# Transformer layer on one core: cumulative gate sums added by small products from a resident tile, more gate tiles computed before decode, gate weights loaded by SyncE

## The chip, the cores and the metric

One core of one Trainium2 chip runs the whole program in one launch. The metric is the device time in microseconds (us). The engines are TensorE (PE; its weight loads are PEld), VectorE (DVE), ScalarE (ACT), GpSimd (POOL) and SyncE (SP), which here only issues DMAs. All data are float32.

## The reference, cut to what matters

One layer over a prompt of 256 tokens and over 8 decode sequences of 8 new tokens each, 320 token columns in all. Each decode sequence has 2048 past keys in 16 pages of 128.

```python
logf = log_sigmoid(ff + fox_f_bias)
cum = cumsum(lf_all, axis=1)                 # 8 fox heads, past and new keys
s = q @ k * scale + cum_q - cum_t            # fox: each key has a bias per head
p = softmax(where(k_pos <= q_pos, s, NEG_INF)); o_fox = p @ v
o_slc = attention over the 16 selected blocks of 64 keys (others NEG_INF), 2 key groups
o_win = attention over the last 512 keys;  o_cmp = attention over compressed keys
g_a, g_b = split(sigmoid(mg))                # mg = u @ W, 2 x 2048 columns: "the gates"
h = x + (g_a * (o_fox @ w_up_fox) + g_b * (o_nsa @ w_up_nsa)) @ w_out
y = h + mixture_of_experts(rms_norm(h))
```

What is touched by the change is, for the decode sequences, the bias `-cum` of each past key and head, the mask of selected blocks, and when and by whom the product for `mg` is fed.

## The kernel before

The program is a row of stages, each a `Block` in which every engine has its own instruction list; semaphores order them: compression of the past keys, projections, `prompt_stage` (from about 668 to 844 us), `decode_stage` (844 to 1362 us), merge, and the experts.

The product for `mg` is 32 tiles (`2 * KD`) of 128 output rows. A tile n needs a 1 MB weight block and 16 (`KD`) accumulating products of 128x128 weights with 320 columns. None of it depends on the attention, so it is used as filler: `fill` puts single products between the steps of the other work, wherever the tables say. `NP = 10` tiles are given to the prompt stage (`FILL`, L710: 64 products before the units, the other 96 spread over the 34 rounds of 3 places that the 32 prompt heads take), 22 to the decode stage (`UPTO` and `ENDS`, L717, from `SHARE`, L715). A tile that is done must be copied out of PSUM before its bank is used again: in the prompt stage two banks alternate (ACT copies, L975), in the decode stage there is one bank, 7 (DVE copies, L1431), and TensorE waits on `g_kept` before the next tile's first product (L1216). There are two buffers for decode weights, `gw[0]` and `gw[1]`.

Decode goes sequence by sequence (b), in nine steps: four score steps ("k", q = 0 to 3, each over a set of four pages of keys), "soft" (new keys, window, softmax) and four value steps ("v"). The page sets go through a ring of three buffers of 4 x 640 KB. SyncE issues every page load in order; before set n it waits until set n-3 was used (L1152), issues four page loads, and then does what belongs to the gate tiles that ended in a step listed in `ENDS`: wait for `g_kept`, store the tile. The loads of gate weights are GpSimd's (L1192 to 1196): it waits only for `g_done` of the tile before last.

```python
for n in range(NP + 1, 2 * KD):
    pool.wait_ge(m.g_done, n - 1)
    pool.dma_start(m.gw[n % 2], a["w_gate"][n, :, :] ...).then_inc(gate_in[n % 2], 16)
```

A score step (`scores`, L1226) is 12 products of a 128x32 weight tile (queries) with 512 key columns, four column groups j next to each other in the array, then 4 products (L1240) with a 72x32 weight tile and 512 columns of `selmask_all`. Its 72 rows hold both extra terms: rows 0 to 63 are `-cum` of (sequence, head), picked by a one in `extra`; rows 64 to 71 are the block pattern, with the mask of the selection in `extra`. `-cum` comes there from `ncum[:, page, b, head]` at the start of decode: 16 transposes (L1201), four PSUM copies, two on DVE (L1443) and two on ACT (L1362). `queries(b)` (L1389) fills `extra` for each sequence. The mask itself is made in the prompt stage: four products (L868) turn `rank`, DVE scales them (L1051).

A profile names an fp32 product twice: one logical product is two MATMUL records (704 records for the 352 products of L1217).

## Time and profile before

| | |
|---|---|
| Three runs | 2282.91, 2284.13, 2284.65 us, median 2284.13 |
| Profiled execution, its own time | 2282.91 us |
| Its span, first to last instruction | 2281.1 us |
| Mean granted TensorE clock | 0.934 |
| TensorE busy | 1997.1 us (88%) |
| HBM read and written | 702.38 and 39.59 MB |
| Stages | prompt 668 to 844 us, decode 844 to 1362 us |

1.8 us of the time lie around the span. A slice of the page is 57 us: the prompt stage is slices 12 to 15 and the decode stage 15 to 24, counted from 1. The chain that the page follows back from the last instruction reaches only to 1693 us, so it does not cover the two stages that the change touches; these are read from windows, timelines and waits.

### The profile page before, as it was taken

The page shows a single profiled execution, that of the slowest core. Times are in us where ns is not written, and L with a number is a line of the kernel's source. Part 1 is how long each engine was busy: PE and PEld are TensorE (multiplying, and loading weights), DVE is VectorE, ACT ScalarE, POOL GpSimd, SP SyncE. Part 2 cuts the span into 40 slices and gives each one's busy share as a digit, 9 for nine tenths or more (in the row PEclk, how much of TensorE's full clock was granted, in tenths as well). Part 3 has the DMA queues.
Part 4 walks back from the last instruction along what each step waited for, and adds up shares of the span by engine and source line. Part 5 has one row for each costly group of instructions (what it writes and reads, how often), then busy time and mean ns, then how long its engine had stood idle before and what let it go on. Part 6 is the DMA issues. An engine that isn't in the chain of part 4 may idle for free. (4 is left out here: it accounts for less than half of the span.)

```text
span 2281.1 us, 32026 instructions
## 1 busy us (share of the span) xinstructions
PE 1997.1 (88%) x12753; PEld 1213.7 (53%) x12753; DVE 537.3 (24%) x1127; ACT 235.3 (10%) x621; POOL 119.9 (5%) x138
## 2 busy tenths in 40 slices
PE   7999999999999998999999989999926777778673
PEld 7888677777766764554545557744412233223221
DVE  3545021232414551111111111100131111111112
ACT  0001111111111430000000011000100000000000
POOL 0000000000000000000000000000001121212111
PEclk8999999999999999999999999999967888889887
DMA  8563734332242329999999986423198999999998
GB/s 277 175 195 111 281 124 188 126 111 93 93 163 76 114 79 405 403 402 403 402 402 398 393 324 232 152 97 141 67 403 363 396 408 418 411 410 387 405 414 329
DMA packets 155646, 614.28 MB, mean 269 GB/s; under 512 B 31377, under 2 KB 72482, under 8 KB 120674
## 3 DMA queue, kind: packets, MB, share of 16 engines
q1 hardware_dynamic: 108530, 527.85, 58.9%
q0 software_dynamic: 28272, 67.09, 8.2%
q10 hardware_dynamic: 18696, 17.31, 2.6%
q8 instruction: 101, 1.65, 0.3%
q14 instruction: 47, 0.39, 0.0%
HBM read 702.38 MB, written 39.59 MB: 325 GB/s over the span
## 5 line engine op out<-in xcount | busy, mean ns | idle before, releaser
L515 PE MATMUL bank<-ut,wring 128*128 128x320 f32 x1408 | 385.3, 434 | 1.1 <-PEq L212 1.1
L515 PEld LDWEIGHTS bank<-ut,wring 128*128 128x128 f32 x1408 | 267.7, 191 | 111.9 <-issue 3.2
L1217 PE MATMUL bank<-ut,zt 128*128 128x320 f32 x704 | 213.1, 445 | 12.8 <-DVE zt L1431 12.8
L2142 PE MATMUL bank<-wdn,par 128*32 128x512 f32 x512 | 90.1, 838 | 111.0 <-issue 108.9
L1217 PEld LDWEIGHTS bank<-ut,zt 128*128 128x128 f32 x704 | 126.2, 189 | 96.5 <-issue 55.3
L2113 PE MATMUL bank<-wgu,arena 128*32 128x512 f32 x1024 | 118.3, 602 | 0.8 <-DVE arena L2193 0.8
L1599 PE MATMUL bank<-wring,arena 128*128 128x512 f32 x256 | 111.7, 594 | 1.6 <-DVE arena L1684 1.6
L678 DVE RECIPROCAL selmask<-selmask 128x320 f32<-128x320 f32 x30 | 64.5, 2149 | 201.1 <-ACT selmask L652 201.1
L827 PE MATMUL bank<-ut,wring 128*128 128x320 f32 x320 | 108.5, 451 | 0.5 <-DVE ncum L1067 0.5
L2142 PEld LDWEIGHTS bank<-wdn,par 128*32 128x32 f32 x512 | 18.5, 134 | 144.5 <-issue 141.9
L2214 DVE COPY arena<-bank 128x512 f32<-128x512 f32 x52 | 36.0, 692 | 233.0 <-PE bank L2142 230.2
L1448 DVE TENSOR_REDUCE wring<-bank 128x1 f32<-128x512 f32 x32 | 22.1, 692 | 274.2 <-PE bank L1240 274.2
L1599 PEld LDWEIGHTS bank<-wring,arena 128*128 128x128 f32 x256 | 48.0, 190 | 62.8 <-issue 60.6
L2113 PE MATMUL bank<-wgu_x,arena 128*32 128x512 f32 x640 | 79.5, 639 | 0.9 <-DVE arena L2193 0.9
L2113 PEld LDWEIGHTS bank<-wgu,arena 128*32 128x32 f32 x1024 | 35.9, 114 | 81.7 <-issue 80.5
L1560 PE MATMUL bank<-zt,wring 128*128 128x320 f32 x256 | 73.8, 442 | 5.8 <-DMA wring<-in_w_merge 5.8
L1195 POOL DMA_DIRECT2D zt<-in_w_gate x21 | 18.6, 888 | 1052.3 <-POOLq L729 600.4
L1235 PE MATMUL bank<-arena,wring 128*32 128x512 f32 x504 | 60.1, 611 | 13.7 <-DMA arena<-in_kv_k 12.1
L1560 PE MATMUL bank<-onsa,wring 128*128 128x320 f32 x256 | 71.5, 432 | 0.0
L2124 PEld LDWEIGHTS bank<-stack,arena 128*128 128x128 f32 x416 | 51.2, 194 | 34.4 <-issue 34.4
L827 PEld LDWEIGHTS bank<-ut,wring 128*128 128x128 f32 x320 | 56.9, 196 | 18.0 <-issue 7.4
L2092 PE MATMUL bank<-cst,arena 128*128 128x128 f32 x208 | 35.1, 316 | 33.6 <-DMA arena<-u_tok,tok_at 17.5
(416 smaller groups left out, 2231.1 us busy)
## 6 DMA issues: line engine op xcount, KB each, us to landing
wgu<-in_w_gu SPq DMA_DIRECT2D x128, 1024.0 KB, 15.6
wdn<-in_w_dn SPq DMA_DIRECT2D x32, 2048.0 KB, 24.5
arena<-in_kv_v SPq DMA_DIRECT2D x88, 640.0 KB, 14.9
arena<-in_kv_k SPq DMA_DIRECT2D x84, 640.0 KB, 11.3
wring<-in_w_proj SPq DMA_DIRECT2D x44, 1024.0 KB, 4.8
wring<-in_w_merge SPq DMA_DIRECT2D x32, 1024.0 KB, 4.8
wring<-in_kv_k SPq DMA_DIRECT2D x44, 640.0 KB, 11.3
wring<-in_kv_v SPq DMA_DIRECT2D x40, 640.0 KB, 14.2
```

Of the source, the lines that this page charges most:

```text
L515: last = nc.tensor.matmul(m.bank[:, 2 + s % 2, 0:T], m.wring[:, s, k * P:(k + 1) * P], m.ut[:, k, :], start=(k == 0), stop=(k == KD - 1))
L678: step(nc.vector.reciprocal(rn[:, q, :], rn[:, q, :]))
L827: last = nc.tensor.matmul(m.bank[:, 6 + n % 2, 0:T], m.wring[:, n % 3, k * P:(k + 1) * P], m.ut[:, k, :], start=(k == 0), stop=(k == KD - 1))
L1217: last = nc.tensor.matmul(m.bank[:, 7, 0:T], m.gw[n % 2][:, k // 2, k % 2 * P:(k % 2 + 1) * P], m.ut[:, k, :], start=(k == 0), stop=(k == ...
L1235: nc.tensor.matmul(m.bank[rows(j), q, :], qp[:, b % 2, 96 * j + 32 * e:96 * j + 32 * e + 32], k[:, :, h * P:(h + 1) * P], start=(e == 0), ...
L1560: last = nc.tensor.matmul(m.bank[:, 2 * (j % 2) + k // FH, 0:T], m.wring[:, j % SLOTS, k * P:(k + 1) * P], src, start=(k % FH == 0), stop= ...
L1599: last = nc.tensor.matmul(m.bank[:, OB[half][2 * b + c], :], mix[:, k, b * P:(b + 1) * P], m.wring[:, n % SLOTS, i * 1024 + c * 512:i * 10 ...
L2092: last = nc.tensor.transpose(m.bank[:, 2 + kg % 2, j * P:(j + 1) * P], e.xg[:, k * P:(k + 1) * P], m.c("ident"))
L2113: last = nc.tensor.matmul(m.bank[q * TW:(q + 1) * TW, i % 2, :], u[:, k, lo:lo + TW], w[:, k, :], start=(k < 4), stop=(k >= KD - 4))
L2124: last = nc.tensor.matmul(m.bank[:, 4 + i % 2, f * TW:(f + 1) * TW], e.part[:, f * P:(f + 1) * P], e.stack[:, :], start=True, stop=True)
L2142: last = nc.tensor.matmul(m.bank[j * TW:(j + 1) * TW, 6 + i % 2, :], e.hid[:, i % 2, f * TW:(f + 1) * TW], w[:, f, cols:cols + 512], start ...
L2214: nc.vector.tensor_copy(e.yt[j % NY], m.bank[:, 6 + j % 2, :]).then_inc(y_ready, 1)
```

## The change

Four things change.

- `NP` goes from 10 to 14 and `SHARE` from 5 and 4 to 4 and 3: 64 of the 512 filler products move from the decode stage to the prompt stage, one from each score and value step. "first" to "past" in `FILL` stay as they are, so in the prompt stage all 64 go to the places between the heads.
- `-cum` no longer goes through `selmask_all`. `ncum` is laid out by sequence, turned in place by 8 transposes of 128x128 and two DVE copies, so that `ncum[:, b]` has a row for each (page, head). Each score step adds it by 16 products of a 128x16 weight tile (`spread`, the identity with each column eight times) with the 128 columns of `ncum[:, b]`. ACT has no part in it any more.
- The mask product keeps its 4 products with 512 columns, now with 33 rows (all blocks, `blockof`), and its weights `maskq` are made once in the prompt stage: one transpose of `rank`, a copy, four `tensor_scalar`, and a `memset` of `maskq` near the stage's start. `queries` no longer fills `extra`.
- Gate weights of decode are loaded by SyncE, in line with the page loads: tile 15 behind the second page set, tile n+2 in `gates`, ahead of tile n's store. GpSimd's list is gone.

```diff
-NP = 10
+NP = 14
...
-SHARE = {"k": 5, "soft": 7, "v": 4}
+SHARE = {"k": 4, "soft": 7, "v": 3}
...
-            for q in range(4):
-                last = nc.tensor.matmul(m.bank[64:72, 2, q * P:(q + 1) * P], rank[:, 8 * q:8 * q + 8], ident,
-                                        start=True, stop=True)
-            done(last)
+            done(nc.tensor.transpose(m.bank[0:NSB, 2, 0:P], rank, ident))
...
+            nc.vector.memset(m.maskq, 0.0)
...
-            step(nc.vector.tensor_scalar(m.masks, m.bank[64:72, 2, :], -NEG, NEG, ALU.mult, ALU.add))
+            step(nc.vector.tensor_copy(selt[0:NSB, :], m.bank[0:NSB, 2, 0:P]))
+            for e in range(2):
+                for jj in range(2):
+                    last = nc.vector.tensor_scalar(
+                        m.maskq.rearrange("p b (g j) c -> p b g j c", g=G)[:, :, :, jj, 16 + 8 * e:24 + 8 * e],
+                        selt[0:NSB, :].rearrange("p (b g t) -> p b g t", b=NB, g=G), -NEG, NEG, ALU.mult, ALU.add)
+            step(last)
...
+            def load_gate(n):
+                sp.dma_start(m.gw[n % 2], a["w_gate"][n, :, :].rearrange("p (j c) -> p j c", j=8)).then_inc(m.gw_in[n % 2], 16)
+
             def gates(b, *step):
                 for n in ENDS.get((b, step), ()):
+                    sp.wait_ge(m.g_done, n + 1)
+                    if n + 2 < 2 * KD:
+                        load_gate(n + 2)
                     sp.wait_ge(m.g_kept, n + 1)
...
                     gates(b - 1, "v", q)
+                    if b == 0 and q == 1:
+                        load_gate(NP + 1)
...
-            for n in range(NP + 1, 2 * KD):
-                pool.wait_ge(m.g_done, n - 1)
-                pool.dma_start(m.gw[n % 2], a["w_gate"][n, :, :].rearrange("p (j c) -> p j c", j=8)
-                               ).then_inc(gate_in[n % 2], 16)
...
+                for i in range(4):
+                    for j in range(4):
+                        at = ((4 * q + i) * FH + 2 * j) * NT
+                        nc.tensor.matmul(m.bank[rows(j, 16), q, i * P:(i + 1) * P], spread[:, at:at + 16],
+                                         m.ncum[:, b, :, :].rearrange("p g h -> p (g h)"), start=False, stop=False)
...
                 for j in range(4):
-                    last = nc.tensor.matmul(m.bank[rows(j), q, :], extra[:, b % 2, q, j, :],
-                                            m.selmask_all[0:72, q * 512:(q + 1) * 512], start=False, stop=True)
+                    last = nc.tensor.matmul(m.bank[rows(j), q, :], m.maskq[:, b, j, :], m.blockof[:, q * 512:(q + 1) * 512],
+                                            start=False, stop=True)
...
-            pe.wait_ge(cum_ready, 5)
+            pe.wait_ge(cum_ready, 3)
...
-            step(nc.vector.memset(m.snew_all[0:72, 512:1536], 0.0))
-            nc.vector.tensor_copy(m.spread.rearrange("p (n t) -> p n t", t=NT), bc(ident[0:FH, 0:FH], NT)).then_inc(cum_ready, 1)
-            queries(0)
+            nc.vector.tensor_copy(spread.rearrange("p (n t) -> p n t", t=NT), bc(ident, NT)).then_inc(cum_ready, 1)
+            for b in range(2):
+                queries(b)
...
             for x in range(2):
-                nc.vector.tensor_copy(m.cum_rows[:, x * 512:(x + 1) * 512], m.bank[0:NB * FH, x, :]).then_inc(cum_ready, 1)
-            queries(1)
+                nc.vector.tensor_copy(m.ncum[:, 4 * x:4 * x + 4, :, :].rearrange("p b g h -> p (b g h)"), m.bank[:, x, :]
+                                      ).then_inc(cum_ready, 1)
```

TensorE's list in the prompt stage, between two prompt heads (L827 is the filler; L906 to L959 of before are the heads' products, L903 to L956 of the changed kernel), before and then now:

```order
L827 MATMUL bank<-ut,wring 128x320
L931 MATMUL bank<-cst,arena 128x128 x3
L958 MATMUL bank<-arena,vt 128x128
L959 MATMUL bank<-arena,vt 128x256
L827 MATMUL bank<-ut,wring 128x320
L906 MATMUL bank<-arena,zt 128x15 x2
L827 MATMUL bank<-ut,wring 128x320
```

```order
L827 MATMUL bank<-ut,wring 128x320 x2
L928 MATMUL bank<-cst,arena 128x128 x3
L827 MATMUL bank<-ut,wring 128x320
L955 MATMUL bank<-arena,vt 128x128
L956 MATMUL bank<-arena,vt 128x256
L827 MATMUL bank<-ut,wring 128x320 x2
L903 MATMUL bank<-arena,zt 128x15 x2
```

Where about one filler product stood in a place, one or two stand.

TensorE's list in decode, sequence 0, the score steps q = 1 and 2 (L1235 and L1236 are the key products, L1240 and L1246 the mask, L1217 and L1218 the filler, L1241 the new products), before and then now:

```order
L1235 MATMUL bank<-arena,wring 32x512 x12
L1240 MATMUL bank<-selmask,snew 32x512 x4
L1217 MATMUL bank<-ut,zt 128x320 x5
L1235 MATMUL bank<-wring 32x512 x12
L1240 MATMUL bank<-selmask,snew 32x512 x4
L1217 MATMUL bank<-ut,zt 128x320 x5
```

```order
L1236 MATMUL bank<-arena,wring 32x512 x12
L1241 MATMUL bank<-ncum,snew 16x128 x16
L1246 MATMUL bank<-selmask,wring 32x512 x4
L1218 MATMUL bank<-ut,zt 128x320 x4
L1236 MATMUL bank<-wring 32x512 x12
L1241 MATMUL bank<-ncum,snew 16x128 x16
```

One filler product left the step, and 16 small ones came in between the keys and the mask.

SyncE's list in decode, sequence 3, behind the load of the last value set (waits in brackets), before and then now:

```order
L1156 DMA arena<-in_kv_v 128x1280
L1155 TENSOR_LOAD pages
L1155 ISA x2
L1156 ISA
L1156 DMA arena<-in_kv_v 128x1280
L1162 DMA gates<-zt 128x2x160 [waits g_kept]
L1155 TENSOR_LOAD pages [waits set_used]
```

```order
L1159 DMA arena<-in_kv_v 128x1280
L1158 TENSOR_LOAD pages
L1158 ISA x2
L1159 ISA
L1159 DMA arena<-in_kv_v 128x1280
L1163 DMA zt<-in_w_gate 128x8x256 [waits g_done]
L1171 DMA gates<-zt 128x2x160 [waits g_kept]
L1158 TENSOR_LOAD pages [waits set_used]
```

The load of gate weights stands behind four page loads and their wait for the ring, where GpSimd had a list of its own.

## Rows read from the trace of the kernel before

**Rows 1.** The page's second part: tenths of each of 40 slices of 57 us.

```profile
PE   7999999999999998999999989999926777778673
...
PEclk8999999999999999999999999999967888889887
DMA  8563734332242329999999986423198999999998
```

**Rows 2.** Windows: from:to, length, busy us (x instructions) of each engine, clock, DMA.

```profile
core 0: us, PE busy (x) PEld busy (x) DVE busy (x) ACT busy (x) POOL busy (x), PEclk, DMA share, GB/s
668.00:844.00 176.00, 167.75 (x833) 120.25 (x833) 84.58 (x305) 53.22 (x196) 0.00 (x0) 0.97 0.28 98
844.00:1362.00 518.00, 479.17 (x5056) 266.32 (x5056) 88.82 (x292) 46.59 (x139) 18.65 (x21) 0.99 0.99 389
900.00:1254.00 354.00, 328.78 (x3472) 180.19 (x3474) 56.22 (x183) 28.24 (x86) 13.27 (x15) 0.99 1.02 402
1346.00:1362.00 16.00, 10.43 (x146) 7.09 (x144) 1.49 (x7) 1.88 (x2) 0.00 (x0) 0.93 0.34 115
1370.00:1380.00 10.00, 10.00 (x38) 7.06 (x38) 1.38 (x3) 2.10 (x3) 0.00 (x0) 1.00 1.05 424
```

**Rows 3.** Waits, decode stretch 844 to 1362 us: us in total, times, longest.

```profile
POOL zt L1195 <- PE bank L1217: 451.9, 20, 27.5
...
PE bank L1235 <- DMA arena<-in_kv_k: 12.1, 9, 2.4
...
PE bank L1311 <- DMA arena<-in_kv_v: 5.7, 3, 2.6
```

**Rows 4.** A group by line, same stretch: busy us, mean ns | idle before.

```profile
L1217 PE MATMUL bank<-ut,zt 128*128 128x320 f32 x704 | 213.1, 445 | 12.8 <-DVE zt L1431 12.8
```

**Rows 5.** Timeline of TensorE, prompt stretch: start us, us, group, idle before.

```profile
669.25 1.07 PE L844 MATMUL bank<-arena 128*32 128x127 f32 x32 [0.19 <-DVE arena L1018]
670.26 6.25 PE L827 MATMUL bank<-ut,wring 128*128 128x320 f32 x16
...
687.16 8.86 PE L827 MATMUL bank<-ut,wring 128*128 128x320 f32 x32
695.96 1.04 PE L868 MATMUL bank<-cst,arena 128*8 128x128 f32 x8
696.93 3.76 PE L872 MATMUL bank<-arena 127*128 127x32 f32 x32
704.00 0.38 PE L877 MATMUL bank<-arena 64*8 64x64 f32 x2 [3.32 <-DVE arena L1060]
```

**Rows 6.** Waits of TensorE from 724 to 844 us.

```profile
PE bank L931 <- DVE arena L1109: 1.8, 5, 0.6
```

**Rows 7.** DMA queues in the window 900 to 1254 us: packets, MB, share.

```profile
q1 hardware_dynamic: 31552, 125.98, 89.1%
q0 software_dynamic: 4080, 15.73, 12.4%
```

**Rows 8.** Timeline of TensorE in the decode stretch, one batch and the end.

```profile
1003.59 1.88 PE L1217 MATMUL bank<-ut,zt 128*128 128x320 f32 x6
...
1019.61 2.42 PE L1217 MATMUL bank<-ut,zt 128*128 128x320 f32 x8
...
1030.70 2.42 PE L1217 MATMUL bank<-ut,zt 128*128 128x320 f32 x8
...
1351.81 1.08 PE L1332 MATMUL bank<-wring,arena 128*32 128x128 f32 x32
1352.82 0.42 PE L1335 MATMUL bank<-vt,arena 64*32 64x128 f32 x8
```

**Rows 9.** DMA issues, 835 to 1370 us: xcount, KB each, median us to landing.

```profile
arena<-in_kv_v SPq DMA_DIRECT2D x88, 640.0 KB, 14.9
...
zt<-in_w_gate POOLq DMA_DIRECT2D x21, 1024.0 KB, 11.7
```

**Rows 10.** Timeline of SyncE's queue in the same batch.

```profile
1020.46 3.64 SPq L1156 DMA_DIRECT2D wring<-in_kv_v  x4
```

More of the change, by code:

```diff
@@ L169, in __init__ @@
         self.wflat = self.wring[:, :, :].rearrange("p s n -> p (s n)")
-        self.masks = self.wflat[64:72, 7168:7168 + 4 * P]
-        self.spread = self.wflat[0:FH, 7680:7680 + FH * NT]
+        self.maskq = self.wflat[0:NSB, 7168:8192].rearrange("p (b j c) -> p b j c", b=NB, j=4)
         self.rows_in = sem("decode_rows_in")
@@ L1066, in _ @@
                 dve.wait_ge(pe_s, E_PAST + 2 * h + 1)
-                step(nc.vector.tensor_scalar(m.ncum[:, :, :, h].rearrange("p g b -> p b g"), m.bank[
-                    :, (5, 1)[h % 2], 0:P].rearrange("p (b g) -> p b g", b=NB), -1.0, None, ALU.mult))
+                step(nc.vector.tensor_scalar(m.ncum[:, :, :, h], m.bank[:, (5, 1)[h % 2], 0:P].rearrange(
+                    "p (b g) -> p b g", b=NB), -1.0, None, ALU.mult))
             chain = Chain(dve, back_step)
@@ L1137, in decode_stage @@
         set_used, win_in = sem("set_used"), sem("win_in")
-        gate_in = [sem(f"gate_in{s}") for s in range(2)]
         cum_turned, cum_ready, qp_ready = sem("cum_turned"), sem("cum_ready"), sem("qp_ready")
@@ L1167, in _ @@
             at = C_AT["blockof"][0]
-            sp.dma_start(m.block_rows, a["consts"][64:72, at:at + PAGES * P]).then_inc(m.rows_in, 16)
+            sp.dma_start(m.blockof, a["consts"][0:NSB, at:at + PAGES * P]).then_inc(m.rows_in, 16)
             for b in range(NB):
@@ L1189, in _ @@
                 sp.dma_start(m.wring[:, s, :], a["w_merge"][s, :, :]).then_inc(m.w_in[s], 16)
-        @block.gpsimd
-        def _(pool):
-            for n in range(NP + 1, 2 * KD):
-                pool.wait_ge(m.g_done, n - 1)
-                pool.dma_start(m.gw[n % 2], a["w_gate"][n, :, :].rearrange("p (j c) -> p j c", j=8)
-                               ).then_inc(gate_in[n % 2], 16)
         @block.tensor
         def _(pe):
-            for g in range(PAGES):
-                last = nc.tensor.transpose(m.bank[0:NB * FH, g // 4, (g % 4) * P:(g % 4 + 1) * P],
-                                           m.ncum[:, g, :, :].rearrange("p b h -> p (b h)"), ident)
+            for b in range(NB):
+                last = nc.tensor.transpose(m.bank[:, b // 4, (b % 4) * P:(b % 4 + 1) * P],
+                                           m.ncum[:, b, :, :].rearrange("p g h -> p (g h)"), ident)
             last.then_inc(cum_turned, 1)
@@ L1253, in new_scores @@
                 for j in range(4):
-                    nc.tensor.matmul(m.bank[rows(j, 16), 4, 0:NT], m.spread[:, 16 * j:16 * j + 16],
+                    nc.tensor.matmul(m.bank[rows(j, 16), 4, 0:NT], spread[0:FH, 16 * j:16 * j + 16],
                                      m.ncn[:, b * NT:(b + 1) * NT], start=False, stop=False)
@@ L1357, in _ @@
         def _(act):
-            for s in range(2):
-                act.wait_ge(m.g_out[s], 16 * (NP // 2))
-            act.wait_ge(cum_turned, 1)
-            for x in range(2, 4):
-                nc.scalar.activation(m.cum_rows[:, x * 512:(x + 1) * 512], m.bank[0:NB * FH, x, :], ACT.Copy
-                                     ).then_inc(cum_ready, 1)
             for b in range(NB):
@@ L1434, in _ @@
             nc.vector.memset(qp, 0.0)
-            nc.vector.memset(pn, 0.0)
-            step(nc.vector.memset(m.snew_all[0:72, 512:1536], 0.0))
-            nc.vector.tensor_copy(m.spread.rearrange("p (n t) -> p n t", t=NT), bc(ident[0:FH, 0:FH], NT)).then_inc(cum_ready, 1)
-            queries(0)
-            for s in range(2):
-                dve.wait_ge(m.g_out[s], 16 * (NP // 2))
+            step(nc.vector.memset(pn, 0.0))
+            nc.vector.tensor_copy(spread.rearrange("p (n t) -> p n t", t=NT), bc(ident, NT)).then_inc(cum_ready, 1)
+            for b in range(2):
+                queries(b)
             dve.wait_ge(cum_turned, 1)
             for x in range(2):
-                nc.vector.tensor_copy(m.cum_rows[:, x * 512:(x + 1) * 512], m.bank[0:NB * FH, x, :]).then_inc(cum_ready, 1)
-            queries(1)
+                nc.vector.tensor_copy(m.ncum[:, 4 * x:4 * x + 4, :, :].rearrange("p b g h -> p (b g h)"), m.bank[:, x, :]
+                                      ).then_inc(cum_ready, 1)
             for b in range(NB):
```

28 lines of the change are left out of this document (9 added, 19 removed).

## The prediction, before the changed kernel ran

> **What bounds the kernel now.** I read the slices first, to see which engine is full in the stages that the change touches. TensorE shows 9 in nearly every slice from the prompt stage to the end of decode; DMA shows 1 to 4 in the prompt stage and 9 through decode (slices 16 to 22) [rows 1]. Then the windows. In the prompt stage TensorE is busy 167.75 of 176 us while DMA has a share of 0.28; in decode it is busy 479.17 of 518 us, and in the steady part, 900 to 1254 us, DMA has a share of 1.02 at 402 GB/s with TensorE at 328.78 of 354 us [rows 2]. So the prompt stage is bound by TensorE alone. In decode DMA is full and TensorE nearly: it waits 12.1 + 5.7 us for pages [rows 3] and 12.8 us, 19 times, for the copy of a finished gate tile out of bank 7 [rows 4]. Two resources with 7% between them: work taken from one of them brings only what the other lets through. The chain of waits ends before these stages and says nothing on them.
>
> **The price of a filler product.** 32 records of L827 in a row start at 687.16 and the next group at 695.96: 275 ns a record, 0.55 us a product [rows 5]. The "mean ns" of a group (445) is latency, not price, since products overlap. 64 products are 128 x 0.275 = 35.2 us.
>
> **Prompt stage: plus 32.8 us.** It takes on those 35.2 us. They can hide only in time in which TensorE waits there. All 64 go between the heads, after 724 us, and there the only wait of size is 1.8 us for DVE's scaling of the probabilities [rows 6]; I let 1.5 of it vanish. The bound from the other side is all idle of the stage, 176 - 167.75 = 8.25 us [rows 2], though most of that lies before the heads, where `FILL` is unchanged. Four more weight loads and stores meet DMA at 0.28 and cost nothing. The mask's four products (8 records, 695.96 to 696.93, 0.97 us, one behind another at 121 ns) become one record: minus 0.9 us, passed on in full, since the value products and then DVE's chain to 704.00, for which TensorE waits 3.32 us, all follow them [rows 5]. DVE's new copy and four scalings stand where one scaling stood and lie beside the 32 value products, whose 3.76 us cover them; without cover they would add under 2 us. The `memset` of `maskq` lies beside the first fillers. Sum: 35.2 - 1.5 - 0.9 = 32.8; bounds 26 and 35.
>
> **Decode, TensorE's side: minus 6.5 us.** It loses 35.2 us of fillers. 22 tiles become 18, so about four of the 19 waits for bank 7 go: minus 2.7 us [rows 4]. It gains 16 products x 32 score steps = 512, that is 1024 records. The trace has their like: L844, 128x32 weights with 127 columns in four column groups, 32 records from 669.25 to 670.26 [rows 5]; and L1332, 128x32 with 128 columns, 32 records from 1351.81 to 1352.82 [rows 8]. Both give 31.6 ns a record. That the weights are 16 wide instead of 32 I count at nothing. 1024 x 0.0316 = 32.4 us. Eight transposes less, about 0.9 us, end in a wait for the second page set. Sum: -35.2 - 2.7 + 32.4 - 0.9 = -6.4. The likeness bounds the price from below; from above it is the 121 ns of products that do not run side by side [rows 5], which is a rival below. The mask product keeps its 512 columns; its fewer rows (33 for 72) I count at nothing. DVE loses the two `queries` parts and gains a wider `spread` copy in place of a memset; this lies beside the 8 fillers that open the stage.
>
> The Trainium skill speaks against this term: "TensorE: Matmul & The Clock Gate", section "Back-to-back issue gap", puts a stream of weight load and product pairs with 128 columns at about 81 ns each. By that, an estimate, the 1024 records would be 83 us. The two rows with the same shape and four column groups show 31.6 ns, so I go by the rows.
>
> **Decode, DMA's side: minus 12 us.** Four gate loads of 1.05 MB leave. GpSimd's queue moved 15.73 MB for 12.4% of 354 us, 2.79 us a MB [rows 7]: 4.19 MB are 11.7 us. Four stores of 0.16 MB at SyncE's 2.50 us a MB (125.98 MB for 89.1% [rows 7]) are 1.6 us. The larger `blockof` load, 33 rows of 8 KB for 8, adds 0.2 MB, 0.5 us. Sum -12.8; I take -12. If the 17.8 MB of gate loads that stay became as cheap a MB as the pages, another 5 us would go: that is the far bound. Since DMA is what is full, this side decides: after it, TensorE's demand (479.2 + 12.8 - 6.4 = 485.6 us) still fits into 518 - 12 = 506 us, though the score steps get longer by 16 x 2 x 0.0316 - 0.55 = 0.46 us and the value steps shorter by 0.55, which suits the ring of three sets a little less. At the end, where the pages are in (DMA 0.34 from 1346 us [rows 2]) and TensorE alone runs, two value steps have a filler less: minus 1.1 us.
>
> **Decode, the late gate loads: plus 2.5 us.** SyncE's order has a price. Take a tile that ends in the filler behind the last score step, as tile 21 does in sequence 3. In the batch of [rows 8] that filler starts at 1003.59 and takes 5 x 0.55 us, so its buffer is free at about 1006; but SyncE stands before the last value set's load, which waits for the first value set's use, 1019.61 [rows 8], and then issues four pages, 3.64 us [rows 10]. So the gate load goes out at about 1024, 18 us late, and lands 12 to 15 us later [rows 9], 1036 to 1039. Tile 23's first product is wanted in the third value step, 1030.70 [rows 8]: 5 to 8 us late. GpSimd issued at once. Counting the 32-tile table through, this falls on one tile; three more (16's, 25's and 27's successors) come out 0 to 2 us late, the rest in time. That is up to 14 us of waits of TensorE, in which DMA keeps up to two sets (5.2 MB, 13 us at 402 GB/s) in hand, and TensorE has 506 - 486 = 20 us to make them good. I take 2.5 us at the end, bounds 0 and 14.
>
> The rows show 11.7 us for 1 MB on GpSimd's queue against 14.9 us for a 640 KB page on SyncE's [rows 9]. The Trainium skill, "DMA: Bandwidth & Descriptors", section "Queues, rings and completion order", says that a DMA engine takes turns between the queues that have work. By that, a gate load on a queue of its own did not stand behind the page loads, and on SyncE's it will, so it would land nearer to the late end of the span above.
>
> Decode in all: -12 - 1.1 + 2.5, that is -10.6 us; bounds -20 (dearer gate queue, no lateness) and +3 (all lateness stays). I take -11.
>
> **The sum.** 2282.91 (the profiled execution's own time, 1.8 above its span) + 32.8 - 11 = 2304.7. The median of the three runs lies 1.2 above that execution: 2305.9, so 2306 us, 0.95% slower. In words: 35 us of fillers leave a stage where they were half hidden by DMA and go to one where nothing hides them, and the room that they leave is taken by the small products.
>
> **The rivals.**
> A. Decode gives nothing back. Late gate loads, and score steps that now ask TensorE for more while value steps ask for less, eat the DMA's gain. For it: the 93% of TensorE and the 14 us above. Against it: the ring keeps DMA at a share of 1.02 already with waits of TensorE up to 2.6 us [rows 2, 3]. Time: 2284.1 + 32.8 = 2317.
> B. The gate loads get cheaper on SyncE's queue, and decode falls to what TensorE needs: 485.6 plus its start and the wait at the stage's end, about 7 us, is 493, minus 25. Time 2284.1 + 32.8 - 25 = 2292. For it: 2.79 against 2.50 us a MB [rows 7]. Against it: that alone is 5 us.
> C. Not slower: decode's DMA runs faster once a single queue feeds it. The place is the steady part of decode; from 1370 to 1380 us, with no gate loads on GpSimd's queue, the trace has 424 GB/s [rows 2]. The 518 x 0.389 = 201.5 MB less 4.65 would then take 464 us and TensorE alone would decide; if its 31 us of waits also went, decode would be 484 us, minus 34, and the kernel 2283. It decides from about 420 GB/s and no wait of TensorE left; both are needed. Against it: the rate held at 402 GB/s over 354 us, the 424 are for another kind of load, and the change adds waits.
> D. The small products do not run side by side: 16 wide weights, one and the same moving tile, and outputs of 16 rows might cost the 121 ns of L868 each [rows 5]. 1024 x 0.121 = 124 us, TensorE's demand 485.6 - 32.4 + 124 = 577 us plus 7: decode 584, plus 66, time 2284.1 + 32.8 + 66 = 2383. Against it: L844 and L1332 [rows 5, 8]. The 81 ns that the Trainium skill's "Back-to-back issue gap" gives would be a milder form of it.
> That the change does not do what it says I rule out for the fillers: the order of instructions shows them moved.
>
> **How the numbers follow.** Forecast (2306, own range 2298 to 2313) 0.70, A 0.14, B 0.07, C 0.04, D 0.05. The range of 8 in 10 reaches to A on one side and to B on the other: 2293 to 2319; what is left out is C, D and some of A and B. A measurement of this kernel can tell 0.2%, 4.6 us, from no change. Only C is not slower; it is split, with a rest for errors of mine in the prompt stage: faster 0.03, same 0.04, slower 0.93.
>
> **What would show it.** Right: the prompt stage 31 to 35 us longer with TensorE busy through it and its filler group at 448 records; decode 8 to 14 us shorter with DMA still at a share of about 1; 32 records of L1241 in about 1 us; the waits for bank 7 down to about 15; a wait of TensorE for gate weights of some us in sequence 3. Wrong: a prompt stage less than 26 us longer (the fillers were hidden), a decode stage shorter by over 25 us (DMA was not its bound, or got faster), or longer than before (small products dearer, or gate loads that stop TensorE).

## The result, and the profile after

The changed kernel takes 2320.05 us (median of four runs, 2313.83 to 2320.31) against 2283.52 us for the kernel before (four runs, 2278.09 to 2284.65): a ratio of 1.0165 [1.0145, 1.0185]. It is slower by 36.5 us by the medians, by 1.65% by the ratio. Forecast were 2306 us and a range of 2293 to 2319. The sign was right; the size was not: the time lies 14 us above the forecast and 1 us above the range, and nearest to rival A (2317).

The page of the kernel after, same part and slices of 58 us, to be held against [rows 1]:

```profile
PE   7999999999999998999999899999945786868673
...
PEclk9999999999999999999999999999967897979887
DMA  8654734332242229999999987432198999999998
GB/s 273 192 173 138 264 123 186 124 117 83 99 167 84 70 108 365 397 372 371 379 404 388 377 325 270 157 118 109 73 366 365 401 409 413 412 409 391 398 416 329
```

The last row of the kernel before:

```profile
GB/s 277 175 195 111 281 124 188 126 111 93 93 163 76 114 79 405 403 402 403 402 402 398 393 324 232 152 97 141 67 403 363 396 408 418 411 410 387 405 414 329
```

TensorE is as full as it was. What differs stands in this row: slices 16 to 23, which lie wholly or nearly in decode, move 365 to 404 GB/s, where before they move 393 to 405. The windows say it in numbers: the prompt stage, the decode stage, and the same steady stretch of 354 us.

```profile
core 0: us, PE busy (x) PEld busy (x) DVE busy (x) ACT busy (x) POOL busy (x), PEclk, DMA share, GB/s
667.20:869.30 202.10, 196.38 (x924) 142.82 (x920) 85.27 (x307) 53.81 (x199) 0.00 (x0) 0.98 0.32 109
869.30:1397.40 528.10, 482.55 (x5945) 268.93 (x5945) 78.35 (x239) 45.53 (x137) 0.00 (x0) 0.97 0.96 373
900.00:1254.00 354.00, 328.10 (x4094) 184.57 (x4093) 53.05 (x166) 32.59 (x101) 0.00 (x0) 0.98 0.99 385
```

I take the stage ends from the first filler of the prompt stage, the first turning transpose of decode, and the first product of the merge. Before, by the same marks, the prompt stage is 174.0 us (670.3 to 844.3; TensorE busy 166.5) and decode 517.9 us (844.3 to 1362.2; busy 479.1). So:

| profiled execution | before | after | difference | forecast |
|---|---|---|---|---|
| start of the prompt stage | 670.3 | 667.2 | -3.1 | 0 |
| prompt stage | 174.0 | 202.1 | +28.1 | +32.8 |
| decode stage | 517.9 | 528.1 | +10.2 | -11 |
| the rest | | | +0.2 | 0 |
| span | 2281.1 | 2316.5 | +35.4 | +21.8 |

The start is not the change's work: over all kernels below it lies anywhere between 664.7 and 672.3 us, though nothing ahead of it differs. A difference of one profiled execution is therefore good to some 3 us; where less matters, I go by the ratios.

The prompt stage came out near its forecast. Decode got 10 us longer instead of 11 us shorter, and that is the whole miss. TensorE's waits from 844 to 1420 us (who waited for whom: us in total, times, longest), which takes in decode and the merge's first wait:

```profile
PE bank L1236 <- issue: 10.2, 3, 4.3
PE bank L1218 <- DMA zt<-in_w_gate: 10.0, 4, 3.7
PE bank L1218 <- DVE zt L1423: 7.4, 11, 0.7
PE bank L1236 <- DMA arena<-in_kv_k: 7.1, 4, 2.3
...
PE bank L1236 <- DMA wring<-in_kv_k: 3.5, 1, 3.5
...
PE bank L1317 <- DMA arena<-in_kv_v: 1.1, 3, 0.6
PE bank L1317 <- DMA wring<-in_kv_v: 0.7, 1, 0.7
```

Against [rows 3] the row for gate weights is new: four waits, 10.0 us. And the key products (L1236) wait 20.8 us in the other rows, 10.2 of them in only three pieces that the profile can give no releaser ("issue"), where the key products of before wait 12.1 us in nine pieces and 2.4 us in three without a releaser, 14.5 us in all. Both are seen at work in one batch. First TensorE:

```profile
971.89 2.91 PE L1218 MATMUL bank<-ut,zt 128*128 128x320 f32 x10
978.10 2.50 PE L1218 MATMUL bank<-ut,zt 128*128 128x320 f32 x4 [3.29 <-DMA zt<-in_w_gate]
...
990.41 0.40 PE L1321 MATMUL bank<-arena 128*32 128x128 f32 x8
...
1002.68 1.88 PE L1218 MATMUL bank<-ut,zt 128*128 128x320 f32 x6
1007.73 4.31 PE L1236 MATMUL bank<-arena,wring 128*32 128x512 f32 x24 [3.17 <-issue]
...
1017.27 2.78 PE L1236 MATMUL bank<-wring 128*32 128x512 f32 x24
1019.87 1.06 PE L1241 MATMUL bank<-ncum,snew 128*16 128x128 f32 x32
1020.86 1.06 PE L1246 MATMUL bank<-selmask,wring 33*32 33x512 f32 x8
```

Then SyncE's queue in the same stretch (start, us until the queue is free again, what was issued):

```profile
960.31 3.98 SPq L1159 DMA_DIRECT2D arena<-in_kv_v  x4
964.34 0.58 SPq L1163 DMA_DIRECT2D zt<-in_w_gate  x1
964.96 6.42 SPq L1171 DMA_DIRECT2D gates<-zt  x1
...
990.72 0.65 SPq L1163 DMA_DIRECT2D zt<-in_w_gate  x1
991.41 2.26 SPq L1171 DMA_DIRECT2D gates<-zt  x1
994.45 3.67 SPq L1159 DMA_DIRECT2D arena<-in_kv_k  x4
```

The first effect: tile 16's last product is in a filler that ends at 952.4 us. Its successor's load is issued at 964.34, 12 us later, behind a page set that had to wait for the ring until 960.31. TensorE has done the ten records at 971.89 by 974.8 and then stands 3.29 us. The second: the store at 964.96, 160 KB, takes 6.42 us to issue, the one at 991.41 2.26 us. In the kernel before, a gate store in decode mostly takes 0.43 or 0.44 us, and up to 1.16:

```profile
995.21 0.44 SPq L1162 DMA_DIRECT2D gates<-zt  x1
```

The queue was busy with load and store until 993.7 us, while the second value set's last product (990.41 and 0.40 us) had already freed the ring for the next sequence's first keys. These were issued at 994.45, 3.6 us later, and TensorE waits 3.17 us for them before 1007.73. With the gate loads on GpSimd (e1 below) the same keys are issued 1.3 us after the ring is free (at 992.11), and the same wait is 1.37 us:

```profile
991.71 0.40 PE L1324 MATMUL bank<-arena 128*32 128x128 f32 x8
...
993.43 4.17 SPq L1160 DMA_DIRECT2D arena<-in_kv_k  x4
...
1006.76 2.78 PE L1239 MATMUL bank<-arena,wring 128*32 128x512 f32 x24 [1.37 <-issue]
```

And in the changed kernel that wait costs more than itself: the 24 key records behind it take 4.31 us instead of 2.78. The granted clock from 1007.7 to 1011.8 is 0.64, from 1017.2 to 1019.9 it is 1.00; full speed is 2.4 GHz, the lower level 1.2, so the stretch behind the wait ran for the larger part at the lower one. After has five such key steps of 4.2 to 4.5 us, at a granted clock of 0.60 to 0.65, each behind a wait of 1.96 to 4.30 us; before has one. Three other key steps of after stand behind waits of 1.23, 1.62 and 2.31 us and take the usual 2.78.

### The profile page after: what moved, and what is told of

Its sections match the earlier page's. It is cut to its first block and busy times, and to the rows that moved or that the text cites. A ratio compares the mean times of both kernels' runs of the same rounds, so it can differ in the third digit from the quotient of the medians.

```text
span 2316.5 us, 33998 instructions
## 1 busy us (share of the span) xinstructions
PE 2026.4 (87%) x13762; PEld 1238.1 (53%) x13762; DVE 529.2 (23%) x1079; ACT 236.1 (10%) x623; POOL 100.9 (4%) x117
## 5 line engine op out<-in xcount | busy, mean ns | idle before, releaser
L514 PE MATMUL bank<-ut,wring 128*128 128x320 f32 x1408 | 385.7, 434 | 1.1 <-PEq L211 1.1
L514 PEld LDWEIGHTS bank<-ut,wring 128*128 128x128 f32 x1408 | 267.8, 191 | 112.1 <-issue 3.6
L1218 PE MATMUL bank<-ut,zt 128*128 128x320 f32 x576 | 179.6, 450 | 17.4 <-DMA zt<-in_w_gate 10.0
L1218 PEld LDWEIGHTS bank<-ut,zt 128*128 128x128 f32 x576 | 102.9, 191 | 90.0 <-issue 46.5
L827 PE MATMUL bank<-ut,wring 128*128 128x320 f32 x448 | 142.1, 442 | 0.6 <-DVE ncum L1071 0.6
L827 PEld LDWEIGHTS bank<-ut,wring 128*128 128x128 f32 x448 | 79.8, 192 | 27.0 <-issue 6.5
L1236 PE MATMUL bank<-arena,wring 128*32 128x512 f32 x504 | 63.3, 638 | 13.0 <-DMA arena<-in_kv_k 7.1
L2082 PE MATMUL bank<-cst,arena 128*128 128x128 f32 x208 | 34.9, 315 | 36.5 <-DMA arena<-u_tok,tok_at 20.4
```

The source lines that it names most:

```text
L514: last = nc.tensor.matmul(m.bank[:, 2 + s % 2, 0:T], m.wring[:, s, k * P:(k + 1) * P], m.ut[:, k, :], start=(k == 0), stop=(k == KD - 1))
L827: last = nc.tensor.matmul(m.bank[:, 6 + n % 2, 0:T], m.wring[:, n % 3, k * P:(k + 1) * P], m.ut[:, k, :], start=(k == 0), stop=(k == KD - 1))
L1218: last = nc.tensor.matmul(m.bank[:, 7, 0:T], m.gw[n % 2][:, k // 2, k % 2 * P:(k % 2 + 1) * P], m.ut[:, k, :], start=(k == 0), stop=(k == ...
L1236: nc.tensor.matmul(m.bank[rows(j), q, :], qp[:, b % 2, 96 * j + 32 * e:96 * j + 32 * e + 32], k[:, :, h * P:(h + 1) * P], start=(e == 0), ...
L2082: last = nc.tensor.transpose(m.bank[:, 2 + kg % 2, j * P:(j + 1) * P], e.xg[:, k * P:(k + 1) * P], m.c("ident"))
```

## The experiments

Unless said otherwise an experiment is the kernel before or after with one edit. "after" is the changed kernel. The ratio is always to the kernel before, run on the same chip.

### e1: the changed kernel with GpSimd's own list for the gate loads

```diff
-                    if n + 2 < 2 * KD:
-                        load_gate(n + 2)
...
+        @block.gpsimd
+        def _(pool):
+            for n in range(NP + 1, 2 * KD):
+                pool.wait_ge(m.g_done, n - 1)
+                pool.dma_start(m.gw[n % 2], a["w_gate"][n, :, :] ...).then_inc(gate_in[n % 2], 16)
```

> The changed kernel with one part undone: the gate weights of decode are loaded by GpSimd again, from its own list. Theory Q (SyncE's queue): the changed decode stage got 10 us longer instead of 11 us shorter because gate loads on SyncE's queue stop that queue (the store behind each load takes 2 to 7 us to issue, where it took 0.5) and move in 1 KB packets, so page loads start late. Then this kernel has a decode stage of 507 +- 4 us and a time of about 2300 us, 1.007 of before, with DMA back at a share of 1.02. Theory S (the small products): the 1024 records make the score steps too long for the ring, whoever loads the gates. Then decode stays at 525 to 530 us and the time at 2318.

Measured: 2306.16 us, 1.0100 [1.0074, 1.0126]. Its decode stage, by its window:

```profile
874.80:1387.00 512.20, 476.71 (x5945) 267.17 (x5945) 78.44 (x239) 45.45 (x137) 15.09 (x17) 0.98 0.99 385
```

Decode is 15.9 us shorter than after's, the time 14 us. TensorE is idle for 35.5 us instead of 45.5, and busy 5.8 us less with the same 5945 records: that second part is mainly the clock (0.98 for 0.97): two key steps of over 4 us are left of five, which is some 5 us. So the gate loads in SyncE's list, for which I had put 2.5 us, are worth some 15; e1 takes back their place in the list and their time on the queue together and can't tell one from the other. The result lies between the two theories, much nearer to Q, but 1 us above Q's range for decode and 6 us above its time. The rest of the change still leaves decode at -5.7 us where -13 was forecast without the queue.

### e2: the kernel before with the gate loads on SyncE, as the change places them

> The kernel before with one part of the change: gate weights of decode loaded by SyncE, in the same places of its list as in the changed kernel. Theory Q: decode gets longer than 518 us by 17 to 25 us (21 gate loads instead of 17), the time about 2305. Theory S: no change, 2284 within 5 us.

Measured: 2347.29 us, 1.0295 [1.0268, 1.0323]. The effect is there alone and is far larger: +65 us, more than the whole change, where theory Q had 2305.

```profile
PE bank L1214 <- DMA zt<-in_w_gate: 63.3, 12, 8.6
```

```profile
840.30:1424.30 584.00, 501.46 (x5056) 277.05 (x5057) 88.89 (x292) 46.59 (x139) 0.00 (x0) 0.93 0.90 346
```

(The first is its row of waits, the second its window of decode.) With 22 tiles instead of 18 and five products a score step instead of four, the fillers reach the next tile sooner, and 12 tiles come late by up to 8.6 us. The page sets do not make it good: the DMA share is 0.90. A set can be loaded only when TensorE has used one; while TensorE stands at a filler, the ring stands too. That is where the prediction's "DMA keeps up to two sets" in hand broke: it is what TensorE draws on after a wait, not what the DMA goes on working at.

### e3: the kernel before with `NP = 14` and shares 4, 7, 3

> The kernel before with one part of the change: NP = 14 and the shares 4, 7, 3, so 64 filler products move to the prompt stage; no small products, gates by GpSimd. Both theories: prompt stage 28 to 33 us longer. Decode falls by what four gate tiles less cost DMA, 12 us, if DMA decides (time 2302); if TensorE decided, it would fall by up to 35 us and the time would be about 2280.

Measured: 2298.33 us, 1.0076 [1.0053, 1.0099].

```profile
872.00:1376.90 504.90, 448.39 (x4928) 243.87 (x4928) 86.84 (x288) 46.52 (x139) 15.08 (x17) 0.98 0.99 390
```

Prompt +30.7, decode -13.0 us: the forecast's -12 for the DMA and -1.1 for the tail, closer than one execution can tell. Here DMA decides nearly alone: TensorE is idle for 56.5 us.

### e4: e1 with `NP = 10` and shares 5, 7, 4: small products, mask and copies alone

> The changed kernel with NP = 10 and the shares 5, 7, 4 again and gates by GpSimd: what is left of the change are the small products, the mask and the turned sums. By the price of 31.6 ns a record TensorE's demand in decode rises by 31 us to 523, over DMA's 511: decode about 530 us, time about 2295 (theory Q). Theory S, small products dearer than their likeness (50 to 80 ns, or with stalls around them): decode 545 to 575 us, time 2310 to 2340.

Measured: 2297.42 us, 1.0063 [1.0038, 1.0089].

```profile
844.00:1376.10 532.10, 505.34 (x6072) 288.85 (x6072) 80.38 (x243) 45.52 (x137) 18.65 (x21) 1.00 0.98 380
```

TensorE is busy for 26.2 us more than before, decode is 14.2 us longer, though the DMA has nothing more to move. On the top of e3 the same products cost less: e1 against e3, busy +28.3, decode +7.3 us.

### e12: e1 with each small product issued twice

The bias counts double in the output.

```diff
-                for i in range(4):
+                for i in range(8):
+                    i = i % 4
                     for j in range(4):
```

> The changed kernel with GpSimd's gate loads (e1), each of the 16 small products of a score step done twice, so the bias of the past keys counts double: 1024 records more. At 31.6 ns they are 32 us of TensorE; its demand in decode goes from 494 to 526, over DMA's 505: decode 533 to 540 us (e1: 512), time 2327 to 2334. If a record cost 50 ns or more in this place, decode would be above 550 and the time above 2345; if they are hidden, below 520.

Measured: 2329.43 us, 1.0203 [1.0186, 1.0221]. The small products of a score step and the mask behind them:

```profile
877.35 1.93 PE L1245 MATMUL bank<-ncum,snew 128*16 128x128 f32 x64
879.21 1.06 PE L1250 MATMUL bank<-selmask,wring 33*32 33x512 f32 x8
```

Start to start, the 64 records take 1.86 us, 29 ns each. The whole stage has 1024 records more, is busy 505.32 us (+28.6) and 538.1 us long (+25.9). The price of a small record stands, 28 to 31 ns; rival D is out. What changes is how much of it shows: of the first 28 us of small products 7 show, of the next 29 us 26.

### e5: e2 with the gate load and store ahead of the next page set

```diff
                 for q in range(4):
+                    gates(b - 1, "v", q)
                     if b or q:
                         load_set(b, "k", q)
-                    gates(b - 1, "v", q)
...
                 for q in range(4):
+                    gates(b, "k", q)
                     load_set(b, "v", q)
-                    gates(b, "k", q)
```

> The kernel before with its gate loads on SyncE's queue (e2), but what SyncE does for a finished gate tile (load, store) stands ahead of the next page set's load instead of behind it. In e2 TensorE waited 63 us for gate weights. Theory O (order): those waits come from the place in SyncE's list, a ring wait and four page issues too late. Then they fall below 20 us and the time from 2347 to 2285 to 2300. Theory K (kind of transfer): gate loads on SyncE's queue land late and cost more because they go in 1 KB packets and stop the issue of what follows them (store 2 to 8 us). Then the place matters little: waits for gate weights above 40 us or as long waits for pages, time above 2320.

Measured: 2284.35 us, 1.0012 [0.9995, 1.0030], no difference from the kernel before. One call moved ahead of the page set in each of the two loops takes back all 63 us of e2; TensorE's waits for gate weights fall from 63.3 to 5.4 us (three, the longest 3.5). SyncE's queue carries the gate loads here too, so the cause is the place in the list, not the queue. The stores are slow here as well, up to 11.7 us:

```profile
988.61 1.39 SPq L1159 DMA_DIRECT2D zt<-in_w_gate  x1
990.04 7.45 SPq L1167 DMA_DIRECT2D gates<-zt  x1
```

### e6: the changed kernel with the same edit

> The changed kernel with the same reordering as e5. Theory O: it comes to what it is with GpSimd's loads (e1), 2306. Theory K: it stays at 2316 to 2322.

Measured: 2310.32 us (four runs, 2305.8 to 2320.36), 1.0120 [1.0085, 1.0155]. No wait for gate weights is left in its profile, yet it stays above e1's 1.0100. In the profiled execution, which was the slowest of the four (2320.36), decode takes 526.1 us and TensorE waits:

```profile
PE bank L1236 <- issue: 13.8, 6, 3.4
...
PE bank L1236 <- DMA wring<-in_kv_k: 5.2, 2, 2.8
```

The keys of a sequence's first sets still come late. What is left in the list besides the place is the slow store. The median lies between the two theories.

### e13: e6 with the store behind the page set

> The changed kernel with the gate load ahead of the next page set (as e6) and the finished tile's store behind it, so that the page loads and not the store follow the gate load on SyncE's queue. If what is left of SyncE's price in e6 (2310 against 2306) is the store, which takes 2 to 8 us to issue behind a gate load and holds up the pages, the time falls to 2304 to 2307. If any DMA behind a gate load is held up the same way, the first page load takes the delay over: 2309 to 2313.

Measured: 2313.82 us (2313.67 to 2324.87), 1.0153 [1.0134, 1.0172]. Not better than e6, and by the ratio not to be told from the changed kernel; its profiled decode, 518.6 us, is 9.5 us shorter than after's. SyncE's queue says why:

```profile
961.16 0.59 SPq L1163 DMA_DIRECT2D zt<-in_w_gate  x1
965.32 8.05 SPq L1159 DMA_DIRECT2D arena<-in_kv_v  x4
973.41 0.43 SPq L1174 DMA_DIRECT2D gates<-zt  x1
```

Now the store takes 0.43 us and the page set 8.05 us instead of 3.65 (most others of these sets 4.5 to 9.5). The stall belongs to whatever is issued next behind a gate load, not to the store.

### e14: the changed kernel with ScalarE issuing the gate loads

ScalarE waits for `g_done` of the tile before last at nine places of its list and issues the load; SyncE has pages and stores alone.

> The changed kernel with its gate loads issued by ScalarE as in e7, at the moment when the tile before last is done. Neither SyncE's order nor its issue time then has a part: if these two are the whole of the 14 us between the changed kernel and e1, the time is 2300 to 2307. If something else of the queue's kind counts, as the 1 KB packets, it is 2310 or more.

Measured: 2303.18 us, 1.0080 [1.0063, 1.0097]; the queue's price is gone.

```profile
874.50:1380.70 506.20, 472.29 (x5944) 265.95 (x5944) 78.31 (x239) 45.45 (x137) 0.00 (x0) 0.99 1.00 390
```

The loads of gate weights go through a hardware queue here as in the changed kernel, but through ScalarE's; SyncE's stores are back at 0.43 us. TensorE is idle for 33.9 us and busy for 472.3, with no key step over 4 us left. The loads still move in packets of 1 KB, so neither these nor a hardware queue as such is the price; it lies in what SyncE's list had to do, place and stall together. The decode stage is now within 2 us of e3's, which has no small products.

### e7 and e11: ScalarE's gate loads in the kernel before, and with `NP = 8`

> The kernel before with its gate loads issued by ScalarE, as soon as the tile before last is done, on ScalarE's own queue of the same kind as SyncE's. Theory O: issued in time, they cost nothing: 2284 within 6. Theory K: packets of 1 KB at 3.17 us a MB instead of 2.79 make 21 loads 8 us dearer for DMA, and ScalarE's exponentials can come late behind a load: 2292 to 2310.

e7: 2278.0 us, 0.9985 [0.9969, 1.0001]. The lowest median of all, but not one that can be told from the kernel before. Its queues from 900 to 1300 us settle another question, whether gate weights are dear to move:

```profile
q1 hardware_dynamic: 35750, 142.90, 89.6%
q10 hardware_dynamic: 17572, 17.73, 12.6%
```

12.6% of 400 us for 17.73 MB are 2.84 us a MB on ScalarE's hardware queue, against 2.79 on GpSimd's software queue [rows 7]. The gate weights cost nearly the same on either, though ScalarE's queue moves them in packets of 1 KB (17.73 MB in 17572) and GpSimd's in packets of 3.9 KB (15.73 MB in 4080). Both are 12 to 14% dearer than pages (2.50); why, no run shows. On SyncE's queue they can't be read apart from the pages: in the changed kernel it has 98.3% of 354 us for 135.70 MB, and with the pages at 2.50 us a MB that leaves, as an estimate, 3.1 for the 13.6 MB of 13 gate loads. So they did not get cheaper, and rival B had no ground.

> NP = 8 as in e9 with ScalarE's gate loads as in e7. If both differences add up: e7's -3 to -5 us and e9's -2 to -10, 2268 to 2278.

e11: 2281.54 us, 0.9997 [0.9987, 1.0008], no difference; the two did not add up to the 2268 to 2278 expected.

### e8, e9, e10: where the fillers stand

e8 is e1 with shares 3, 7, 4, which takes the filler from the score steps that had got longer. e9 and e10 are the kernel before with `NP = 8` (shares 5, 7, 5) and `NP = 12` (5, 7, 3).

> The changed kernel with GpSimd's gate loads (e1) and the shares 3, 7, 4 in place of 4, 7, 3: one filler product more in each value step and one less in each score step, 35 a sequence as before. In e1 decode took 7 us more than without the small products (512.2 against e3's 504.9). If that is the unevenness of the steps (score steps 6.8 us, value steps 4.35 us of TensorE, page sets every 6.5 us), decode falls to 505 to 508 and the time to 2300 or less. If it is TensorE's plain demand, nothing changes: 2306.

> The kernel before with NP = 8 and the shares 5, 7, 5: 32 filler products go the other way, from the prompt stage to decode. The prompt stage falls by 16 to 17 us. Decode: DMA takes on two gate tiles, 6 us, and TensorE 17.6 us, from a demand of 492 to 510 of 518. If DMA alone decides, decode grows by 6 and the time falls to 2273; if both do, as e4 suggests (31 us more of TensorE cost 14), it grows by 10 to 14 and the time is 2278 to 2282.

> The kernel before with NP = 12 and the shares 5, 7, 3: 32 products moved to the prompt stage, half of e3's. Prompt stage plus 15 to 16, decode minus 6 to 7: time 2292, half of e3's 16 us.

e8: 2305.45 us, 1.0102 [1.0065, 1.0138], as e1. Its profiled decode is 507.5 us, 4.7 under e1's and as expected if the uneven steps cost; the time does not bear that out, but its interval is 17 us wide. Whether it matters that score steps are longer than value steps stays open. e9: 2283.36 us, 0.9996 [0.9986, 1.0007], against 2273 or 2278 to 2282 expected: the prompt stage fell by 6.1 us and not by 16 to 17, as TensorE's idle time there rose from 7.5 to 16.9 us. e10: 2291.17 us, 1.0034 [1.0023, 1.0045]. With e3 this is a row: 8, 10, 12 and 14 tiles in the prompt stage cost 0, 0, +7.8 and +17 us. By the profiles the prompt stage goes -6.1, 0, +14.1, +30.7 and decode +6.6, 0, -6.5, -13.0. Below 10 tiles a filler in the prompt stage covers a wait and both sides balance; above, a tile costs there 7 to 8 us and gives back 3 in decode. Of the four, eight and ten are the best and can't be told apart.

## Why the prediction was right and where it was wrong

The stages of all kernels on which the points rest, from their windows:

| kernel | ratio | decode us | TensorE busy | idle |
|---|---|---|---|---|
| before | 1 | 517.9 | 479.1 | 38.8 |
| e3, fillers alone | 1.0076 | 504.9 | 448.4 | 56.5 |
| e4, small products alone | 1.0063 | 532.1 | 505.3 | 26.8 |
| e1, both, GpSimd loads | 1.0100 | 512.2 | 476.7 | 35.5 |
| e14, both, ScalarE loads | 1.0080 | 506.2 | 472.3 | 33.9 |
| e12, small products twice | 1.0203 | 538.1 | 505.3 | 32.8 |
| e6, after, gate load and store ahead | 1.0120 | 526.1 | 483.4 | 42.7 |
| e13, after, gate load ahead, store behind | 1.0153 | 518.6 | 478.0 | 40.6 |
| after | 1.0165 | 528.1 | 482.6 | 45.5 |

**Prompt stage: within its bounds of 26 and 35, 4.7 us too high.** +28.1 for +32.8, and below the 31 to 35 that the prediction named as its sign of being right. The change's stretch, to be held against [rows 5]:

```profile
667.16 4.57 PE L827 MATMUL bank<-ut,wring 128*128 128x320 f32 x16
...
691.08 0.27 PE L867 MATMUL bank<-cst,arena 128*33 128x128 f32 x1
691.19 3.66 PE L869 MATMUL bank<-arena 127*128 127x32 f32 x32
698.17 0.38 PE L874 MATMUL bank<-arena 64*8 64x64 f32 x2 [3.32 <-DVE arena L1064]
```

The mask is the step that came out exactly: one record of 0.11 us start to start for eight of 0.97, and the wait behind it is 3.32 us in both. The first 16 fillers take 4.57 us here and 6.25 before; in that stretch the clock was granted at 0.72 before and 1.00 after. e10's profile has the 6.26 and e1's, e3's and e4's the 4.57, so it goes by the execution and not by the change: 1.7 us of the difference. Idle time of TensorE in the stage fell from 7.5 to 5.7 us, 1.8 us for the 1.5 put, and the wait of L931 is gone. About 3 us of busy time are left over, that is, 64 products cost somewhat less than 35.2; I have no row for it.

**Decode, DMA's side: right.** With the fillers alone moved e3 shows -13.0 for -12 and -1.1.

**Decode, TensorE's demand: the number right, the step from it wrong.** Forecast were 485.6 us of demand; e1 has 476.7 busy and 10.1 of waits for bank 7, 486.8. The small products take what the two rows said: in the changed kernel, start to start, 32 records take 0.99 us, from 1019.87 to 1020.86 in the batch above. The Trainium skill's 81 ns ("TensorE: Matmul & The Clock Gate", section "Back-to-back issue gap") does not hold for this shape in four column groups; the trace decides, at 31 ns. But "still fits" was read as "costs nothing". The stage is not the larger of two sums. In the table TensorE's idle time never falls under 26.8 us, and work added to a step is hidden only where that step would have waited for its pages. With 56 us of idle (e3) 28 us of products cost 7; with 39 (before) 26 us cost 14; with 35 (e1) 29 us cost 26. So of the 32.4 us, some should have been charged, but how much is not shown: 7 is the difference of two profiled executions (e1 and e3), their ratios give 5.5 us with intervals of 5 us to either side, and e14, which has the small products too, is at 506.2, only 1.3 over e3, though with another engine's gate loads. Which steps hide the products and which don't I did not test either.

**Decode, late gate loads: the term that failed.** I put 2.5 us with bounds of 0 and 14; after against e1 is 15.9 us of decode and 14 us of time, at or above the upper bound; against e14 it is 21.9 us of decode. A decode stage longer than before, through gate loads that stop TensorE, stood in the prediction as a sign of being wrong. The table of due times was right: the four tiles named are the four that waited. 16's successor 3.29 us (named as 0 to 2), 21's 3.71 (5 to 8), 25's 2.32 and 27's 0.68 (0 to 2): 10.0 us for "up to 14". Wrong were two things behind it. First, that these waits would be nearly all made good. The waits of e1, same window and order as after's above:

```profile
PE bank L1239 <- issue: 8.0, 4, 3.2
...
PE bank L1320 <- DMA wring<-in_kv_v: 4.3, 2, 2.9
PE bank L1320 <- DMA arena<-in_kv_v: 3.6, 4, 2.2
PE bank L1239 <- DMA arena<-in_kv_k: 3.0, 2, 2.4
```

Against it after has 10.0 us more for gate weights and 9.1 more for keys (20.8 for 11.7, with 0.7 from a row not shown); 6.1 less for values (1.8 for 7.9) and 2.7 less for bank 7 (7.4 for 10.1) make less than half of that good, and the idle time is up by 10.0 us. While TensorE stands at a filler and the ring is full, the DMA has nothing to do (share 0.96 for 0.99). Second, the trace before could not show that a DMA behind a gate load on SyncE's queue takes long to issue: in the changed kernel the store behind it takes 1.6 to 7.2 us, and the 16 stores that stand alone take 67.7 us of SyncE's queue together, where 0.43 each would be 7 (e13 shows that it is not the store's own). These delay page sets where the ring is free, as in the batch above: 2.3 us there. And behind five of the waits for keys the clock was lower: TensorE's busy time is 5.8 us over e1's. The prediction also had the gate loads land later on SyncE's queue than on GpSimd's; they landed 11.3 us after their issue (median from 900 to 1254 us) against 11.7 before, and 20.2 us on ScalarE's own queue in e14, so that reason for lateness is not borne out.

How much belongs to each? Taking both away leaves 1.0100 (e1) or 1.0080 (e14), from 1.0165: 15 to 19 us together, and this sum is what the runs show. Taking the late place away alone leaves 1.0120 with the store ahead of the page set (e6) and 1.0153 with it behind (e13). So the place comes to 10 or to 3 us and the rest to 5 to 17; the intervals overlap, and e6 scatters over 15 us. That the place counts is shown by e2 and e5, in the kernel before; that the stall is the rest is argued from the queue rows and not shown, the more so as e5 has the stall and loses nothing.

**The sum.** The forecast 2306 is e1's time, 2306.16, but not for its reasons: there the prompt stage is +29.7 and decode -5.7, where +32.8 and -11 had been forecast. Two misses offset each other there, which is luck; in the changed kernel the 14 us of the gate loads in SyncE's list come on top.

**Rivals.** A, decode gives nothing back, has the nearest time, 2317, and the right mechanism in its words on late gate loads; what it says of longer score steps is not shown (e8). I gave it 0.14, because the ring holds a DMA share of 1.02 with short waits; that says nothing of waits that do not come from pages. B and C fall: no DMA got cheaper or faster. D falls by the 0.99 us for 32 records above and by e12.

**Left open.** Why the slow issue costs nothing in the kernel before with SyncE's loads (e5) and, if it is the cause there, 5 to 17 us in the changed one (e6 and e13 against e1 and e14); that the score steps, longer by the small products, want their keys sooner would be a guess. Why e6 has runs 15 us apart.

## What to carry to other kernels

When a load moves to another engine's in-order list, follow the list and not the queue: a refill that stands behind a wait for a ring is late by that wait, and putting it ahead of the wait was worth 63 us here (e2 against e5). Where two resources are both over 90% busy, do not take the larger of their sums: charge added work to the steps that have no wait to cover it, and do not count on the stage's remaining idle time (here it never fell under 27 us, and 29 us of doubled products added 26 us in e12). A wait that the fuller engine draws on a prefetch ring stops the ring's loads as well once the ring is full, so it is made good only in part (here less than half), and the slower clock behind such waits came on top (5.8 us of busy time beside 10.0 of idle).

## What the runs showed of the hardware

- What is issued on SyncE's queue behind a 1 MB load of gate weights (128x8x256) holds the queue for long: a 160 KB store for 1.6 to 7.2 us in the changed kernel and up to 11.7 in e5, a set of four page loads for 8.05 instead of 3.65 us (e13). Behind page loads, the same store mostly takes 0.43 us; with the gate loads on ScalarE's queue (e14) it is back to that. The gate load itself takes 0.58 us. The Trainium skill, "Perfetto Trace Analysis", section "DMA Instruction — HWDGE (DVE, Sync)", has a DMA's profiled time run from the moment its semaphores are satisfied until its descriptors have been generated and the sequencer is free again; DMA engines may start before that when there are more descriptors than the buffer holds. The trace has 0.58 us on the gate load itself and the long time on what follows it; what the follower waits for in that time, no run here shows.
- Read from a queue of their own, gate weights cost 2.84 us a MB in 1 KB packets on a hardware queue and 2.79 in 3.9 KB packets on the software queue; page loads 2.50 [rows 7].
- Behind waits of TensorE of some 2 to 4 us, 24 key records often took 4.1 to 4.5 us instead of 2.78, at a granted clock of 0.60 to 0.65 in the five of the changed kernel. Such steps by kernel (e2 and e12 left out): e4, e7, e9 and e14 none; before, e3 and e11 one; e1 and e10 two; e5 and e8 three; e13 and after five; e6 eight. The length of the wait alone does not decide it: 1.87 us (e5) was followed by one, 3.04 us (e3) was not.
- fp32 products with 16 columns of weights and 128 moving columns, in four column groups, take 28 to 31 ns a record; those with 32 columns of weights took 31.6 [rows 5, 8].
